# A two-block fp32 network on one core: where GpSimd splits the second output projection's first weights, and which engine squares x

**Profiler page.** One profiled execution on the slowest core, in us unless ns is written; L12 is line 12 of the kernel. 1 busy time (PEld: TensorE's weight loads), 2 busy tenths in 40 slices (PEclk: granted clock), 3 DMA queues, 4 the chain that ended last, 5 costly groups with the idle time before them and its releaser, 6 DMA issues. The chain is left out here.

```text
span 2711.5 us, 36716 instructions
## 1 busy us (share of the span) xinstructions
PE 2616.8 (97%) x13899; PEld 2088.2 (77%) x13899; DVE 1233.5 (45%) x1717; ACT 668.6 (25%) x1317; POOL 1186.3 (44%) x946
## 2 busy tenths in 40 slices
PE   7999889999999999999999978998999999999998
PEld 6787458888888888887888767844888888888877
DVE  3233543323333333344634056565235555555568
ACT  3200761200000000024232245464131111111123
POOL 4342144244444444443555342418425555555553
PEclk9999999999999999999999989999999999999999
DMA  3111103111111111122111000002111111111112
GB/s 130 47 48 43 48 17 109 32 47 51 50 46 46 50 50 48 51 82 78 40 51 47 20 2 2 17 1 80 60 32 47 50 46 50 46 50 46 50 54 78
DMA packets 91024, 131.73 MB, mean 49 GB/s; under 512 B 9269, under 2 KB 57632, under 8 KB 90920
## 3 DMA queue, kind: packets, MB, share of 16 engines
q1 hardware_dynamic: 88288, 121.76, 14.7%
q10 hardware_dynamic: 2632, 8.51, 0.8%
HBM read 121.82 MB, written 8.42 MB: 48 GB/s over the span
## 5 line engine op out<-in xcount | busy, mean ns | idle before, releaser
L115 POOL TENSOR_TENSOR w_hi<-w_raw,zero 128x512 fp32r<-128x512 f32 x320 | 380.0, 1188 | 995.1 <-PE bank L1095 450.5
L1093 PE MATMUL bank<-xt_hi,w_hi 128*128 128x512 f32 x1232 | 479.5, 389 | 0.8 <-DVE x_sb L1326 0.8
L1095 PE MATMUL bank<-xt_hi,w_lo 128*128 128x512 f32 x1232 | 479.4, 389 | 0.0
L1094 PE MATMUL bank<-xt_lo,w_hi 128*128 128x512 f32 x1232 | 479.4, 389 | 0.0
L117 POOL TENSOR_TENSOR w_lo<-w_raw,w_hi 128x512 fp32r<-128x512 f32 x320 | 464.6, 1452 | 25.1
L1430 DVE TENSOR_TENSOR x_sb<-bank,x_sb 128x512 f32<-128x512 f32 x320 | 221.2, 691 | 203.5 <-PE bank L1129 203.2
L1093 PEld LDWEIGHTS bank<-xt_hi,w_hi 128*128 128x128 f32 x1232 | 231.2, 188 | 49.2 <-DVE x_sb L1326 1.2
L1095 PEld LDWEIGHTS bank<-xt_hi,w_lo 128*128 128x128 f32 x1232 | 231.2, 188 | 48.1
L1094 PEld LDWEIGHTS bank<-xt_lo,w_hi 128*128 128x128 f32 x1232 | 231.2, 188 | 48.0
L1388 DVE COPY hidden_raw<-bank 128x512 f32<-128x512 f32 x44 | 30.4, 692 | 326.0 <-PE bank L1095 326.0
L178 PE MATMUL bank<-xt_hi,w_hi 128*128 128x512 f32 x448 | 174.6, 390 | 0.0
(11 more groups left out here) (541 smaller groups left out, 4807.8 us busy)
## 6 DMA issues: line engine op xcount, KB each, us to landing
w_raw<-in_w_gate_up_dram SPq DMA_DIRECT2D x88, 256.0 KB, 3.1
w_raw<-in_w_ffn_up_dram SPq DMA_DIRECT2D x88, 256.0 KB, 3.0
w_raw<-in_w_mix_in_dram SPq DMA_DIRECT2D x56, 256.0 KB, 2.7
w_raw<-in_w_down_dram SPq DMA_DIRECT2D x44, 256.0 KB, 2.6
w_raw<-in_w_ffn_down_dram SPq DMA_DIRECT2D x44, 256.0 KB, 2.6
w_raw<-in_w_in_dram SPq DMA_DIRECT2D x40, 256.0 KB, 2.7
x_sb<-in_x_dram SPq DMA_DIRECT2D x4, 1024.0 KB, 8.3
gate_rows<-gate_sums SPq DMA_DIRECT2D x8, 512.0 KB, 5.5
```

The lines of the kernel that those rows point to most:

```text
L115: pool.tensor_tensor(m.w_hi[:, u, :], m.w_raw[:, u, :], zeros, ALU.add).then_inc(m.hi_done, 1)
L1093: pe.matmul(m.psum[b][:, :], u_hi[:, col], m.xt_hi[:, k, tok], start=k == 0, stop=False)
L1094: pe.matmul(m.psum[b][:, :], u_hi[:, col], m.xt_lo[:, k, tok], start=False, stop=False)
L1095: mm = pe.matmul(m.psum[b][:, :], u_lo[:, col], m.xt_hi[:, k, tok], start=False, stop=k == KD - 1)
```

**Old kernel.**

| what | value |
|---|---|
| median of 3 runs | 2711.11 us (2709.6 to 2711.96) |
| the profiled execution's own time | 2713.51 us |
| its span | 2711.5 us |
| PE busy | 2616.8 us (97%) |
| DVE busy | 1233.5 us (45%) |
| POOL busy | 1186.3 us (44%) |
| ACT busy | 668.6 us (25%) |
| mean granted TensorE clock | 0.99 |

**Task.**

```python
# first block, beginning
xn = rms_norm(x, mix_norm_g)                 # x * rsqrt(mean(x*x) + eps) * g
h = xn @ w_in                                # 1024 x 2568
...
# second block, end of its mixer
y_sc = sc_b * causal_dwconv(sc_c * sc_h, w_sconv)            # 256 features: the convolution
o = gated_delta_rule_chunked(l2norm(gq), l2norm(gk), gv, g, beta)
y_gdn = rmsnorm(o, w_gdn_norm) * silu(gz)                    # 512 features: the gating
y_sb = stick_breaking_attention(sq, sk, sv)                  # 256 features
x = x + concatenate([y_sc, y_gdn, y_sb]) @ w_mix_out         # the output projection
```

**Patch.** In `first_stage`, ACT loads its function table before it issues the small loads, and not after them. Of the second pair of x, ACT now squares both tiles (2 and 3) and scales tile 3, and DVE scales tile 2 alone, ahead of the copies of `cols`. In `read_stage`, POOL splits the output projection's first four slices at the beginning of the stage, before the gating, and takes the convolution's remainders (`xt_lo` 0 and 1) right behind the gating; before, it did both at the end of the stage. The wait on `weighed` for `QUIET` goes away. The small tile `elast` moves out of the memory of `w_lo`, since `w_lo` is now written while the scan still reads `elast`.

```diff
--- before.py
+++ after.py
@@ -217,6 +217,7 @@
     summed, sums_out = m.sem("gates_summed"), m.sem("gate_sums_out")
     lnr, stat_done = m.sem("ln_rstd_done"), m.sem("ln_stat")
     cols = [1544, 1544 + 512, 1024, 0, 512]
+    DVE_SQUARES = (0, 2, 3)
     VECTORS = ("mix_norm_g", "out_norm_g", "ffn_norm_g", "w_norm_mix_2", "w_norm_ffn_2", "b_s", "w_sconv_2",
                "w_gdn_conv_2", "w_gdn_norm_2")
 
@@ -358,6 +359,7 @@
 
         @block.scalar
         def _(act):
+            act.preload_act_table_set(LN_EXP)
             act.wait_ge(made, 1)
             for name in VECTORS:
                 vec = a[name]
@@ -367,14 +369,16 @@
             f = a["w_ffn_conv_2"].rearrange("a b c -> (a b c)").rearrange("(r p) -> r p", p=P)
             act.dma_start(rows[0:88, 1, :], f[0:88, :]).then_inc(in_rows, 16)
             act.dma_start(rows[0:44, 2, :], f[88:132, :]).then_inc(in_rows, 16)
-            act.preload_act_table_set(LN_EXP)
 
             step = in_turn(m, act, "act")
 
             def square_pair(j):
                 act.wait_ge(in_x[j], 16)
                 step(act.activation(junk_a[:, :], x_sb[:, 2 * j, :], ACT.Square, accum_out=ss[:, 2 * j:2 * j + 1]))
-                act.wait_ge(sq_d, j + 1)
+                if j == 1:
+                    step(act.activation(junk_a[:, :], x_sb[:, 3, :], ACT.Square, accum_out=ss[:, 3:4]))
+                else:
+                    act.wait_ge(sq_d, DVE_SQUARES.index(j) + 1)
                 act.wait_ge(made, 4)
                 step(act.activation(rs[:, 2 * j:2 * j + 2], ss[:, 2 * j:2 * j + 2], ACT.Ln, scale=1.0 / D, bias=m.eps[:, 0:1]))
                 act.activation(rs[:, 2 * j:2 * j + 2], rs[:, 2 * j:2 * j + 2], ACT.Exp, scale=-0.5).then_inc(rdone, 1)
@@ -387,6 +391,8 @@
 
             square_pair(0)
             square_pair(1)
+            act.wait_ge(rdone, 2)
+            act.activation(scaled[:, 3, :], x_sb[:, 3, :], ACT.Identity, scale=rs[:, 3:4]).then_inc(scl, 1)
             act.wait_ge(cols_done, 3)
             for k in range(4):
                 high(0, k)
@@ -430,13 +436,13 @@
             def square(j):
                 dve.wait_ge(in_x[j], 16)
                 if j:
-                    dve.wait_ge(sq_d, j)
+                    dve.wait_ge(sq_d, DVE_SQUARES.index(j))
                 x = x_sb[:, 2 * j + 1, :]
                 dve.tensor_tensor_reduce(junk_d[:, :], x, x, 1.0, 0.0, ALU.mult, ALU.add, ss[:, 2 * j + 1:2 * j + 2]).then_inc(sq_d, 1)
 
             def scale(j):
                 dve.wait_ge(rdone, j + 1)
-                for t in (2 * j, 2 * j + 1):
+                for t in (2 * j, 2 * j + 1) if j != 1 else (2,):
                     dve.tensor_scalar(scaled[:, t, :], x_sb[:, t, :], rs[:, t:t + 1], None, ALU.mult).then_inc(scl, 1)
 
             def low(h, k):
@@ -448,13 +454,12 @@
 
             square(0)
             scale(0)
-            square(1)
+            scale(1)
             dve.wait_ge(made, 5)
             dve.wait_ge(vec_turned, 1)
             dve.tensor_copy(m.cols[:, 0:ROWS1], m.psum[0][:, 0:ROWS1]).then_inc(cols_done, 1)
             dve.tensor_copy(m.cols[:, COL_FFC:COL_FFC + 88], m.psum[0][:, P:P + 88]).then_inc(cols_done, 1)
             dve.tensor_copy(m.cols[:, COL_FFC + 88:COL_FFC + 132], m.psum[0][:, 2 * P:2 * P + 44]).then_inc(cols_done, 1)
-            scale(1)
             dve.wait_ge(cols_done, 3)
             for k in range(4):
                 low(0, k)
@@ -2396,7 +2401,6 @@
     L = len(steps)
     SPLIT_FROM = steps.index((1, 3, 0))
     LAG = 4
-    QUIET = 28
 
     def units(p):
 
@@ -2427,6 +2431,7 @@
                                pattern=[[1, P]], channel_multiplier=-1).then_inc(made, 1)
             pool.tensor_tensor(all_r[:, :], allm[:, :], m.zero[:, 0:1].to_broadcast([P, P]), ALU.add).then_inc(made, 1)
 
+            split_first(m, pool, m.slices)
             for c in range(NT):
                 pool.wait_ge(rs_done, 2 * c + 2)
                 g4 = gz[:, c, :].rearrange("p (h n) -> p h n", h=HG)
@@ -2434,6 +2439,10 @@
                 pool.wait_ge(scaled, c + 1)
                 pool.tensor_tensor(gz[:, c, :], gz[:, c, :], o[:, c, :, :].rearrange("p h n -> p (h n)"),
                                    ALU.mult).then_inc(gated, 1)
+            pool.wait_ge(gated, NT)
+            for k in range(2):
+                pool.wait_ge(sc_hi, k + 1)
+                pool.tensor_tensor(m.xt_lo[:, k, :], sc[:, k, :], m.xt_hi[:, k, :].bitcast(F32), ALU.subtract)
             for p in range(SPLIT_FROM, L):
                 for u, h, bank, g, b in units(p):
                     pool.wait_ge(later, u - LAG + 1)
@@ -2444,12 +2453,6 @@
                     pool.wait_ge(later_split, 2 * (u - 2 * SPLIT_FROM) + 1)
                     pool.tensor_tensor(acc_lo[:, h, :], acc[:, h, :], acc_hi[:, h, :].bitcast(F32),
                                        ALU.subtract).then_inc(later_split, 1)
-            pool.wait_ge(gated, NT)
-            pool.wait_ge(weighed, QUIET)
-            for k in range(2):
-                pool.wait_ge(sc_hi, k + 1)
-                pool.tensor_tensor(m.xt_lo[:, k, :], sc[:, k, :], m.xt_hi[:, k, :].bitcast(F32), ALU.subtract)
-            split_first(m, pool, m.slices)
 
         @block.tensor
         def _(pe):
@@ -2732,7 +2735,7 @@
...
     t_at = {"a_t": m.at("a_t", [P, HG, NT, P], 32), "kd": m.at("kd", [P, HG, NT, P], 48),
-            "elast": m.at("elast", [P, HG, NT], 118.75)}
+            "elast": m.at("elast", [P, HG, NT], 206.75)}
     heads = [qkv[:, 4 * i:4 * i + 4, :] for i in range(3)]
     svt = m.at("sv_t", [P, NT, 4, SBD], 186)
     delta_stage(m, *heads, gates, t_at, sv, svt)
```

**Effect.** New time over old: 0.9985, so close to no change.

The changed kernel takes 2708.12 us in the median of 22 runs (2705.84 to 2711.03), the kernel before 2712.22 us (2709.6 to 2714.72, 22 runs beside them). The ratio is 0.9985, with a 95% interval of 0.9979 to 0.9991: 4.1 us faster, about half of the 8.1 us that were summed up, and 2.1 us above the upper end of the range. The spans of the two profiled executions are 2711.5 and 2705.9 us.

What follows compares the result with a forecast made beforehand. PE was taken to bound nearly all of the span; 4.75 us at the read stage's end and 3.4 us at the beginning were summed to 8.1 us saved, giving 2702.8 us, range 2699.5 to 2706.0.

Steps and rivals of the forecast that it cites:

- the 8.1 us that were summed up: Whole kernel: 4.75 us saved at the end of the read stage plus 3.4 us at the beginning.
- the range: Whole kernel: 2699.5 to 2706.0 us around 2702.8 us; faster by over 0.2% with a chance of 0.85.
- DVE's end, and not POOL's, releases the read stage: 4.75 us: End of the read stage: with POOL's work moved ahead, DVE's end at 1878.10, not POOL's at 1882.85, releases the block.
- POOL has room for the moved work, so nothing waits for it: Read stage: POOL idled during the scan and after the gating, so neither scan nor the attention's splits should wait; no cost.
- some contention: Scan: POOL working without a pause beside the scan's DVE stands against the possible clock gain; no size given.
- The opening: first transposes at 13.0 and not at 16.37, 3.4 us: Beginning: ACT squares tile 3, tiles 2 and 3 are scaled side by side, so PE's first transposes come 3.4 us earlier.
- Behind the opening PE sets the pace, so the shift lasts: First stage after the first transposes: it goes at PE's pace, so the 3.4 us shift should last.
- a way to be slower: Scan chunks slowed by POOL, or clock lower by a tenth in two 67.8 us slices: some 13.6 us lost; slower, chance 0.03.
- The shorter wait leaves PE's clock higher, up to 2 us more: Projection's start: the shorter wait before it may leave PE's clock higher for its first matmuls, up to 2 us more.

**Why the prediction was wrong.**

The change was forecast to save 8.1 us, 4.75 at the end of the read stage and 3.4 at the opening, and it saved 4.1 (ratio 0.9985, 0.9979 to 0.9991). The two savings are real, and a cost that the sum left out stands against them. POOL's two convolution remainders of 2.36 us each were put behind the gating, where the attention begins, and there they hold up two copies of DVE that take 0.22 us each: these took 0.59 and 2.38 us, and PE's chain lost 1.6 us. That is 1.6 of the 4 us by which the saving fell short. The largest other loss in the profiled pair is that of the stage that prepares the gated delta rule's chunks, which took 3.15 us longer at a lower granted clock; that this comes of the change, and that it is so on average, is not shown (below). The 1.6 us are shown from both sides. With the remainders put back at the end of the stage, and all else of the change kept, the copies took 0.22 us each, the stretch from the start of the scan through the attention's first sums took 40.65 us and not 42.25, and the kernel 2707.39 us (ratio 0.9978, 0.9969 to 0.9987). With only an extra pass over the remainders added to the kernel before, at that place, the pair of copies took 2.90 us, the same stretch 43.88 us and not 42.3, and the kernel 2715.69 us (ratio 1.0009, 1.0000 to 1.0018). In eight traces of seven kernels, the stretch is 1.5 to 1.6 us longer with the collision than without it, at either of two granted clocks (0.77 and 0.89 from 1765 to 1780 us).

Point by point:

- *DVE's end, and not POOL's, releases the read stage: 4.75 us.* Right. From the last transposes to the projection's first matmul it was 8.55 us and is 3.78: 4.77 us.
- *POOL has room for the moved work, so nothing waits for it.* This is the step that failed. It asked whether POOL would be ready in time for its own later work, and POOL was: the attention's first DVE instruction came 30.17 us after the clearing of the scan's state in both kernels, and POOL's splits of the sums began at 1823.72 us, after 51.83 us of idleness. It did not ask what DVE does in the same microseconds, although the trace of the kernel before had a sign of it: DVE's square of a tile took 1.22 us while POOL stood idle and 2.28 beside POOL's splits. The forecast named "some contention" beside the scan and gave it no price. The scan's DVE work, which reads PSUM (0.28 to 0.29 us for one subtraction in both kernels), was not slowed at all; the SBUF copies behind the scan were. The Trainium skill, page "SBUF — State Buffer", section "SBUF: two separate sides", describes a pair of SBUF ports that GpSimd shares with those DVE instructions that run in a two-port mode or have two SBUF inputs; it is an exclusive lock, held for a whole instruction by the one that starts first, and the other engine blocks fully. The trace agrees, with a copy of 0.22 us that takes 2.38 and ends 0.1 us after POOL's instruction of 2.35, which had started 0.06 us ahead of it.
- *The opening: first transposes at 13.0 and not at 16.37, 3.4 us.* Right in its mechanism and close in size. They came at 12.44, since the early table load pushed nothing: the first small load is issued at 1.26 us in both traces. Of these 3.9 us, 3.2 were left at 53 us: most of the loss, 0.55 us, came at the transposes that start at 32.81 us, where PE waited 0.33 us for DVE's scaling, as DVE's square ahead of that took 1.92 us beside POOL and not 1.22. So 3.2 lies near the 3.4 in part by luck, as two misses stand against each other. With the opening's part alone the lead was 3.28 us there, and the kernel took 2710.90 us against 2712.84 (ratio 0.9993, 0.9984 to 1.0002).
- *Behind the opening PE sets the pace, so the shift lasts.* It lasted to 1530 us (2.94 us). In the delta stage that follows (the one that prepares the gated delta rule's chunks), the granted clock falls again and again. The stage took 203.46 us in the trace before at a clock of 0.92 (1560 to 1735 us) and 206.61 in the changed one at 0.89, and the lead was gone. These 3.15 us are what came of the lower clock that the forecast had named as a way to be slower and priced at up to 13.6 us. But over eight traces, none of which has other instructions in that stage, it took 203.4 to 206.6 us, and 205.1 with the kernel before plus work that comes only later. So its length varies from run to run, and what it took back in this pair is not shown to be an effect of the change.
- *The shorter wait leaves PE's clock higher, up to 2 us more.* True of this pair, but not of every trace. After 8.27 us of waiting PE began at half pace (0.43 us from matmul to matmul, later 0.23), and after 3.50 us it did so too, for a shorter time: 6 matmuls of the projection start at the slower pace and not 12, and the first 217 took 51.71 us and not 52.80. The Trainium skill, page "TensorE: Matmul & The Clock Gate", section "Part 1: The HAM clock gate", says that the clock is throttled by default and that activity releases it; both restarts agree. With the opening held back by 2.2 us, though, and the same wait (3.51 us), 14 matmuls went at half pace and the 217 took 53.28 us. So the 1.1 us is not a sure gain.
- *The range.* 2699.5 to 2706.0 took every saving of the sum as kept, around a kernel whose runs alone spread over 5 us (2709.6 to 2714.7). The trace that the terms were read from was of an execution that took 2713.51 us, 1.3 above the median of that kernel. The median known then was 2711.11 us, of three runs, and 22 runs gave 2712.22, so 1.1 of the 5.3 us between the forecast 2702.8 and 2708.12 is the starting point. And 2711.11 less the 8.1 of the sum is 2703.0, not 2702.8.

What stays open: the terms at their places add up to 3.2 + 4.77 + 1.1 - 1.6 = 7.5 us, and the medians differ by 4.1 (2.4 to 5.7 by the interval). With the remainders at the end of the stage the kernel gained 6.0 by the ratio (3.5 to 8.4) and 5.1 by the medians, where 9.1 would be expected. Some 3 to 4 us on average are thus not accounted for. In the profiled pair the delta stage alone took 3.15 us, but one pair is no average. Several stretches vary by microseconds from trace to trace: the delta stage by 3.2 us, the long stretch ahead of it (the 201st to the 7,001st matmul) by 2.6 (1473.45 to 1476.05), and the projection's first 217 matmuls by 1.6 (51.71 to 53.28). At the attention's first sums all four traces with the opening's change have a granted clock of 0.89 and the four without it 0.77, which is worth some 1.6 us in the change's favour and makes the gap no smaller. The mean granted clocks of whole runs are no lower with the change: 0.9907 over its 22 runs, 0.9904 over 54 runs of the kernel before that were timed with the other kernels. But a shorter restart at half pace raises that mean too, so whether the change lowers the clock of the other stretches was not settled.

**What to carry to other kernels.**

Before work is moved into idle time of GpSimd, look at what VectorE does in those microseconds: a short SBUF-to-SBUF copy there can wait out a whole GpSimd instruction (here 0.22 us became 2.38), so long GpSimd instructions belong beside VectorE work that reads PSUM, or behind it. A block is left when its last engine is done, so the second to last end tells what shortening the last one is worth, here to 0.02 us. Where the clock of a stage varies by microseconds from run to run, terms from one trace should get a range that holds that variation.

**What was not expected of the hardware.**

- With the same instructions in them and a varying granted clock, the delta stage took 203.4 to 206.6 us, the stretch from the start of the scan to the attention's first sums 40.65 to 42.35 us (without the collision), and the projection's first 217 matmuls 51.71 to 53.28 us after the same 3.5 us of waiting.
- A function table load of 1.28 us (0.81 to 2.09 us) did not hold up the DMA issues behind it in the same queue of ACT: the first went out at 1.26 us, while the load was still running.
